# An MoE block on one core: where the first expert's second weight is loaded, and in what pieces

## The chip, the cores and the metric

The kernel runs on 1 core of one Trainium2 chip. The metric is the device time of one execution in microseconds (us). A program's time is a little longer than the span of its profile, which runs from the first instruction to the last.

## The reference

One layer of a streaming encoder on 256 tokens of width 1024, all in float32:

```python
u = rmsnorm(h, norm_mix); proj = u @ w_in
h = h + concat([rwkv7_mix(...), gla_mix(...)]) @ w_out
u = rmsnorm(h, norm_ffn)
h = h + moe(u, w_router, b_router, w1, b1, w2, b2)   # top 4 of 32 experts
u = rmsnorm(h, norm_ple)
h = h + sigmoid(u @ w_ple_gate) * (p @ w_ple)
return rmsnorm(h, norm_final)

# one expert, for the tokens that chose it
hgl = xb @ w1[e] + b1[e]                             # w1[e]: 1024 x 2048
act = (clip(hgl[:, 1024:]) + 1) * swiglu(min(hgl[:, :1024], 7))
y = (act @ w2[e] + b2[e]) * gate                     # w2[e]: 1024 x 1024
```

With float32 weights an expert has 8 MB of w1 and 4 MB of w2; all 32 are read, 402 million bytes.

## The kernel before, in words

**Stages.** First the mixer: projections with w_in, then the RWKV-7 heads (chunked, with triangular solves in five levels) and the GLA heads, then the product with w_out, to which x is added, and the router. Then a loop over the 32 experts, in pairs (an even and an odd one), each with up to 64 tokens at a time. A last part does the gated per-layer embedding and the final norm.

**Engines.** Every engine runs its own hand-written program in order; they meet at semaphores. SP (`@block.sync`) issues nearly all DMAs in the order in which they are written, so a wait of SP holds up all loads behind it. ScalarE issues two: p and w_ple, behind its wait for pos_ps 3 in the router.

**Weight buffers.** `RING` has 12 slots of 1 MB. In the expert loop `W1B[0]` (even experts) are four chunks of 2 MB in slots 0 to 7, `W1B[1]` (odd experts) four chunks in LG, KA, BU and BKV, `W2B` two chunks in slots 8, 9 and 10, 11. In the text "even 1" is chunk 1 of W1B[0], "odd 2" chunk 2 of W1B[1]. During the mixer the same memory holds other things, so a chunk can be loaded only once these are read. Slots 10 and 11 hold columns of w_in for the GLA gate (the last product with them signals gg_ps 2) and then WU (with WM and U0), REFF and GTS of the RWKV heads; slots 8 and 9 hold GLA operands until go_ps 2.

**SP's order around the change (L345 to L402).** Expert 0's even 0 is loaded early, then w_out in pieces and the norm rows. After go_ps 2 come four pieces of W2B[0], 1024 columns (0.5 MB) each; SP waits for each to land before it issues the next (L368 to L373). After wu_ps 2 come the two halves of x again (L374 to L377): XB was overwritten in the mixer, and x is needed for the residual. The second half waits for the landing of the first, since both count on x_in. Then odd 0 and even 1, odd 3 behind bv_ok, W2B[1] (`load_w2(0, 1)`) behind o_ps 3, the rows of b1 behind ovar 3, even 3 behind wg_used, odd 1 behind yt_ps 4, even 2 behind wout_used, odd 2 behind lg_ps 4. Then `stream` loads the chunks of later experts, each behind the PE's last read of the chunk that it replaces (w1_used, w2_used).

**Who waits for x.** VectorE adds x to the first half of the w_out product at L1113, behind `x_in` 48; PE's transposes of the sum (`turned`, L1821) wait for that, and through them the router and expert 0.

**PE in the loop.** `w1_stage(i)` multiplies the gathered tokens by the four chunks of w1. `w2_stage(i)` gathers the next expert's tokens, turns the hidden values (L1987), scatters the sum of the expert before (`scatter`, with OHGT and YS), then multiplies by the two chunks of w2; between them it turns the next one-hot matrix back (`turn_back`, L1971). For the last expert `w2_stage` calls `turn_back` first and gathers nothing.

Of the kernel before, what the change touches and what calls it, by code (L numbers as in the profile page):

```python
# [76 lines left out]
def hybrid_block(nc, x, p, norm_mix, w_in, shift_mu, rw_w0, rw_w2, rw_a0, rw_a2, rw_g2, rw_kk, rw_ka, rw_rk,  # L77
# [8 lines left out]
    with ExitStack() as ctx:  # L86
# [90 lines left out]
        WU = slot(10).rearrange("p (w t h d) -> p w t h d", w=2, t=TT, h=NH)  # L177
        WM, U0 = (slot(10)[:, 1024 * i:1024 * (i + 1)].rearrange("p (t c) -> p t c", t=TT) for i in range(2))
        REFF = slot(11)[:, 0:1024].rearrange("p (t h w) -> p t h w", t=TT, h=HP)
        GTS = slot(11)[:, 1024:2048].rearrange("p (c h w) -> p c h w", c=2, h=HP)  # L180
# [127 lines left out]
        def _(sp):  # L308
# [56 lines left out]
            for r, src in enumerate((rw_gn_w, rw_gn_b)):  # L365
                sp.dma_start(GNWB[:, r, :], src[0].partition_broadcast(P)).then_inc(rows_in, 16)
            sp.wait_ge(go_ps, 2)
            for n in range(4):  # L368
                if n:
                    sp.wait_ge(landed_2[0], 16 * n)  # L370
                cs = slice(1024 * n, 1024 * (n + 1))
                sp.dma_start(W2B[0][:, cs], w2_v[0, 0, 0][:, cs]).then_inc(landed_2[0], 16)
            sp.wait_ge(landed_2[0], 64)  # L373
            sp.wait_ge(wu_ps, 2)  # L374
# [3 lines left out]
            sp.wait_ge(reff_ps, 1)  # L378
            sp.wait_ge(y_gla, 1)
            load_w1(1, 1, 0)  # L380
            load_w1(0, 0, 1)
            sp.wait_ge(bv_ok, 1)
            load_w1(1, 1, 3)
            sp.wait_ge(o_ps, 3)
            load_w2(0, 1)
# [5 lines left out]
            load_w1(1, 1, 1)  # L391
            sp.wait_ge(wout_used, 1)
            load_w1(0, 0, 2)
            sp.wait_ge(lg_ps, 4)
            load_w1(1, 1, 2)
# [907 lines left out]
        def _(pe):  # L1303
# [640 lines left out]
            def w1_stage(i, h, odd, start=START, ple=None, middle=None):  # L1944
# [6 lines left out]
                for k in range(KC):  # L1951
                    if k == 4 and middle:
                        middle()
                    if k % 2 == 0:
                        pe.wait_ge(on[k // 2], h * 16 + 16)
                    w = W1B[odd][k // 2][:, 2048 * (k % 2):2048 * (k % 2 + 1)]
                    for half in range(2):
                        if ple is not None and k == 0 and half == 1:
                            pe.wait_ge(pt_ok, 2 * ple + 2)
                        mm(bank(4 + half)[0:64, :], XG[:, k, :], w[:, 512 * half:512 * (half + 1)], k == 0, k == KC - 1, True)  # L1960
                        ins = mm(bank(4 + half)[64:128, :], XG[:, k, :], w[:, FF + 512 * half:FF + 512 * (half + 1)], k == 0, k == KC - 1, True)
                        if k == KC - 1 and half == 0:
                            ins.then_inc(h0_ps, 1)
                    if k % 2:
                        ins.then_inc(w1_used, 1)
# [8 lines left out]
            def w2_stage(i, h, odd, last=False, ple=None, held=0, halves=False):  # L1974

                if last:
                    turn_back(i, 6)
                else:
# [11 lines left out]
                pe.wait_ge(ys_ok, i + 1)  # L1990
                scatter(scattered)
                for k in range(KC):
# [10 lines left out]
                    if k % 4 == 0:  # L2003
                        pe.wait_ge(act_ok, i * 2 + (k // 4 + 1))
                        pe.wait_ge(landed_2[k // 4], h * 32 + 16 * (odd + 1) + (0 if k else 48))
# [19 lines left out]
            def pair(h, nb, ple=False, last=False, after=False):  # L2025

                for odd in range(2):
                    for b in range(nb):
# [4 lines left out]
                        if last and odd and ends:  # L2033
                            return
                        if ends:
                            w1_stage(i + 1, h + odd, 1 - odd, 0 if last else START, odd if ple else None)
                        else:
                            w1_stage(i + 1, h, odd)
# [68 lines left out]
```

## Time and profile before

| what | us |
|---|---|
| median of 3 runs (lowest, highest) | 1153.5 (1153.19, 1154.71) |
| the profiled execution | 1154.12 |
| its span | 1152.3 |
| PE busy in the span | 1095.2 (95%) |
| VectorE, ScalarE, GpSimd busy | 317.8, 197.2, 54.6 |
| bytes moved | 432.26 MB, 375 GB/s over the span |

Times in the rows are microseconds from the start of the span. PE is the matmul engine, PEld its weight loads, DVE VectorE, ACT ScalarE, POOL GpSimd; SPq is SP's queue of instructions, which issues DMAs. L372 is line 372 of the kernel; nearly all matmuls stand at L1305, the line of a helper. "a<-b" says that a is written from b; `ring`, `lg`, `ka`, `bu`, `bkv`, `xb` are the buffers named above, `in_w_dram` is w1 or w2 in memory. A number in brackets is the idle time of the engine ahead of the instruction, with what ended it. A DMA's "time to landing" runs from its issue on SP to its completion, so it holds the wait behind earlier DMAs too. A busy PE is not a PE at its peak.

### The profile page before, as it was taken

The numbers are of one execution on the slowest core, as the hardware profiler recorded it, in microseconds if no ns is written. First come the engines' busy times: TensorE is split into PE (matmuls) and PEld (weight loads), VectorE is DVE, ScalarE is ACT, GpSimd is POOL, SyncE is SP. The second block draws the span as 40 slices with busy tenths as digits, with TensorE's granted clock in tenths as the row PEclk, the third lists the DMA queues.
The fourth block names the chain that finished last, engine by engine and source line by source line (L and its number), as shares of the span: only waits on it lengthen the run. The fifth ranks groups of instructions, "written<-read, shape, count | busy, mean of one in ns | idle before, by whom it ended". The sixth has DMA issues, their size and how long they took to land.

```text
span 1152.3 us, 16178 instructions
## 1 busy us (share of the span) xinstructions
PE 1095.2 (95%) x6390; PEld 481.0 (42%) x6392; DVE 317.8 (28%) x742; ACT 197.2 (17%) x384; POOL 54.6 (5%) x104
## 2 busy tenths in 40 slices
PE   8999999999999999999999999999999999999997
PEld 7877776333333333333333333333333333333334
DVE  2364564322222222222221222222222222222223
ACT  3233322212111111111111101111111111111124
POOL 8004220000000000000000000000000000000000
PEclk9999999999999999999999999999999999999999
DMA  9712349999999999999999999999999999999971
GB/s 338 243 44 77 94 162 431 420 428 428 429 428 428 428 428 428 428 428 429 428 428 427 428 427 428 428 429 428 428 428 428 430 428 428 428 429 428 427 312 38
DMA packets 42929, 432.26 MB, mean 375 GB/s; under 512 B 5588, under 2 KB 9032, under 8 KB 17800
## 3 DMA queue, kind: packets, MB, share of 16 engines
q1 hardware_dynamic: 42184, 430.11, 89.3%
q10 hardware_dynamic: 704, 1.58, 0.4%
q8 instruction: 29, 0.48, 0.2%
q14 instruction: 12, 0.10, 0.0%
HBM read 430.62 MB, written 1.05 MB: 375 GB/s over the span
## 4 chain that ended last, share of the span: by engine, by line
PE 56%; DMA 41%; issue 1%; ACT 1%; DVE 1%; SPq 0%; DVEq 0%; ACTq 0%
PE ps L1305 52%; DMA ring<-in_w_dram 32%; DMA ka<-in_w_dram 5%; DMA bkv<-in_w_dram 3%; PE ps L1987 1%; PE ps L1893 1%; PE ps L1971 0%; DMA xb<-in_x_dram 0%; PE ps L1821 0%; PE ps L1441 0%; ACT bu L689 0%; SPq L320 0%; SPq L317 0%; PE ps L1594 0%; DVE t L1021 0%
## 5 line engine op out<-in xcount | busy, mean ns | idle before, releaser
L1305 PE MATMUL ps<-ring,ay 128*64 128x512 f32 x1024 | 241.9, 616 | 32.9 <-DMA ring<-in_w_dram 31.9
L1305 PE MATMUL ps<-ring,gqk 128*64 128x512 f32 x1024 | 224.4, 596 | 5.4 <-DMA ring<-in_w_dram 5.2
L1217 DVE COPY t<-ps 128x512 f32<-128x512 f32 x32 | 22.1, 692 | 494.5 <-PE ps L1305 494.5
L1305 PEld LDWEIGHTS ps<-ring,ay 128*64 128x64 f32 x1024 | 70.8, 140 | 179.4 <-issue 130.4
L1305 PEld LDWEIGHTS ps<-ring,gqk 128*64 128x64 f32 x1024 | 73.7, 138 | 152.9 <-issue 144.5
L1305 PE MATMUL ps<-ring,bu 128*128 128x256 f32 (+1 forms) x256 | 88.7, 494 | 0.3 <-DVE bu L1271 0.3
L795 ACT ACTIVATE t<-ps 128x512 f32<-128x512 f32 x32 | 19.1, 598 | 382.4 <-PE ps L1305 382.4
L1305 PE MATMUL ps<-bu,ring 128*128 128x256 f32 (+2 forms) x352 | 68.2, 360 | 1.2 <-DVE bu L873 1.2
L1305 PE MATMUL ps<-yb,ohgt 64*128 64x512 f32 x264 | 65.6, 615 | 0.8 <-ACT yb L810 0.8
L1305 PEld LDWEIGHTS ps<-bu,ring 128*128 128x128 f32 (+1 forms) x352 | 58.7, 186 | 10.4 <-DMA ring<-in_w_in_dram 1.4
L1305 PEld LDWEIGHTS ps<-ring,bu 128*128 128x128 f32 x256 | 46.7, 190 | 32.3 <-issue 28.8
L1305 PE MATMUL ps<-lg,gqk 128*64 128x512 f32 x256 | 57.8, 593 | 1.9 <-DMA ka<-in_w_dram 1.9
L1305 PE MATMUL ps<-xb,oh 128*64 128x512 f32 x248 | 58.5, 592 | 0.9 <-DVE oh L1175 0.9
L1305 PE MATMUL ps<-bkv,gqk 128*64 128x512 f32 x256 | 57.7, 592 | 1.2 <-DMA bkv<-in_w_dram 1.2
L1222 DVE TENSOR_TENSOR t<-ps,gqk 128x512 f32<-128x512 f32 x64 | 44.0, 688 | 53.3 <-PE ps L1987 53.2
L1305 PE MATMUL ps<-bu,gqk 128*64 128x512 f32 x256 | 57.7, 593 | 0.7 <-DMA bu<-in_w_dram 0.7
L1305 PE MATMUL ps<-ka,gqk 128*64 128x512 f32 x256 | 57.6, 592 | 0.0
L1181 DVE TENSOR_TENSOR gqk<-ps,vc 128x512 f32<-128x512 f32 x31 | 21.5, 692 | 116.7 <-PE ps L1893 116.7
L802 ACT ACTIVATE t<-ay 128x256 f32<-128x256 f32 x64 | 26.6, 416 | 89.7 <-DVE ay L1227 89.7
L810 ACT ACTIVATE yb<-ps 128x512 f32<-128x512 f32 x32 | 19.1, 597 | 123.5 <-PE ps L1305 123.5
L1987 PEld LDWEIGHTS ps<-id,t 128*128 128x128 f32 x256 | 27.5, 141 | 25.4 <-issue 25.1
L1987 PE MATMUL ps<-id,t 128*128 128x128 f32 x256 | 35.1, 280 | 0.0
(370 smaller groups left out, 780.6 us busy)
## 6 DMA issues: line engine op xcount, KB each, us to landing
ring<-in_w_dram SPq DMA_DIRECT2D x126, 2048.0 KB, 24.9
lg<-in_w_dram SPq DMA_DIRECT2D x16, 2048.0 KB, 25.8
bkv<-in_w_dram SPq DMA_DIRECT2D x16, 2048.0 KB, 30.3
ka<-in_w_dram SPq DMA_DIRECT2D x16, 2048.0 KB, 27.3
bu<-in_w_dram SPq DMA_DIRECT2D x16, 2048.0 KB, 28.7
ring<-in_w_in_dram SPq DMA_DIRECT2D x5, 2048.0 KB, 19.8
ring<-in_w_out_dram SPq DMA_DIRECT2D x8, 512.0 KB, 3.7
ring<-in_w_ple_gate_dram SPq DMA_DIRECT2D x4, 1024.0 KB, 26.8
```

What stands on the lines that cost most here:

```text
L795: act.activation(HS[:, 0:512].rearrange("p (j q) -> p j q", j=4), bank(4).rearrange("p (q j) -> p j q", j=4), ACT.Copy).then_inc(hs0, 1)
L802: act.activation(SIG[:, 4 * g:4 * g + 4], GLU[:, 4 * g:4 * g + 4], ACT.Sigmoid, scale=1.702).then_inc(sig_ok, 1)
L810: act.activation(YS, bank(7), ACT.Copy).then_inc(ys_ok, 1)
L1181: dve.tensor_tensor(XG.rearrange("p (h q) s -> p q h s", h=2), bank(6).rearrange("p (q h s) -> p q h s", q=4, h=2), col("norm_ffn", 0, 8). ...
L1217: dve.tensor_copy(HS[:, 512:1024].rearrange("p (j q) -> p j q", j=4), bank(5).rearrange("p (q j) -> p j q", j=4)).then_inc(hs1, 1)
L1222: dve.tensor_tensor(TP[:, cs].rearrange("p c (g s) -> p c g s", g=2), bank(4 + g).rearrange("p (c g s) -> p c g s", c=4, g=2), B1T[:, :, b ...
L1305: return pe.matmul(out_, lhs, rhs, start=start, stop=stop, skip_group_check=shared)
L1893: ins = pe.transpose(bank(6)[:, P * q:P * (q + 1)], paired(XGR, q), ID[:, :])
L1987: ins = pe.transpose(bank(4 + c // 4)[:, P * (c % 4):P * (c % 4 + 1)], HS[:, P * c:P * (c + 1)], ID[:, :])
```

## The change

WU, WM, U0, REFF and GTS move out of slots 10 and 11 into XB, T34 and AY, so that W2B[1] is free after gg_ps 2. W2B[1] of expert 0 is loaded there, in four pieces like W2B[0], which follows. Odd 0, even 1 and odd 3 come next, and the two halves of x behind them (XB now holds WU until reff_ps 1 and o_ps 2). Odd 2 is loaded in two halves, the first behind odd 1. For the last expert, `scatter` and `turn_back` are called inside `w1_stage`, ahead of its chunks 1 and 2.

```diff
--- before.py
+++ after.py
@@ -174,10 +174,10 @@
         SG = slot(9)[:, 512:1280].rearrange("p (c q w) -> p c q w", c=3, q=2)
         KLT = slot(9)[:, 1280:1792].rearrange("p (t h w) -> p t h w", t=TT, h=2)
         GLT = [slot(5)[:, 512 * i:512 * (i + 1)] for i in range(4)]
-        WU = slot(10).rearrange("p (w t h d) -> p w t h d", w=2, t=TT, h=NH)
-        WM, U0 = (slot(10)[:, 1024 * i:1024 * (i + 1)].rearrange("p (t c) -> p t c", t=TT) for i in range(2))
-        REFF = slot(11)[:, 0:1024].rearrange("p (t h w) -> p t h w", t=TT, h=HP)
-        GTS = slot(11)[:, 1024:2048].rearrange("p (c h w) -> p c h w", c=2, h=HP)
+        WU = XB[:, :].rearrange("p (w t h d) -> p w t h d", w=2, t=TT, h=NH)
+        WM, U0 = (XB[:, 1024 * i:1024 * (i + 1)].rearrange("p (t c) -> p t c", t=TT) for i in range(2))
+        REFF = T34[:, 1024:2048].rearrange("p (t h w) -> p t h w", t=TT, h=HP)
+        GTS = AY[:, 0:1024].rearrange("p (c h w) -> p c h w", c=2, h=HP)
         HS_ = T34[:, 0:768].rearrange("p (c w) -> p c w", c=3)
         SRW = BK[:, 0:768].rearrange("p (c h w) -> p c h w", c=3, h=HP)
         GSQ = T34[:, 1024:2048]
@@ -364,35 +364,40 @@
             sp.wait_ge(mat_ps, 8)
             for r, src in enumerate((rw_gn_w, rw_gn_b)):
                 sp.dma_start(GNWB[:, r, :], src[0].partition_broadcast(P)).then_inc(rows_in, 16)
+            def in_pieces(dst, src, signal):
+
+                for n in range(4):
+                    if n:
+                        sp.wait_ge(signal, 16 * n)
+                    cs = slice(1024 * n, 1024 * (n + 1))
+                    sp.dma_start(dst[:, cs], src[:, cs]).then_inc(signal, 16)
+                sp.wait_ge(signal, 64)
+
+            sp.wait_ge(gg_ps, 2)
+            in_pieces(W2B[1], w2_v[0, 0, 1], landed_2[1])
             sp.wait_ge(go_ps, 2)
-            for n in range(4):
-                if n:
-                    sp.wait_ge(landed_2[0], 16 * n)
-                cs = slice(1024 * n, 1024 * (n + 1))
-                sp.dma_start(W2B[0][:, cs], w2_v[0, 0, 0][:, cs]).then_inc(landed_2[0], 16)
-            sp.wait_ge(landed_2[0], 64)
-            sp.wait_ge(wu_ps, 2)
+            in_pieces(W2B[0], w2_v[0, 0, 0], landed_2[0])
+            sp.wait_ge(y_gla, 1)
+            load_w1(1, 1, 0)
+            sp.wait_ge(bv_ok, 1)
+            sp.wait_ge(reff_ps, 1)
+            sp.wait_ge(o_ps, 2)
+            load_w1(0, 0, 1)
+            load_w1(1, 1, 3)
             for t in range(TT):
                 sp.wait_ge(x_in, 16 * (t + 1))
                 sp.dma_start(XB3[:, t, :], x[0, P * t:P * (t + 1), :]).then_inc(x_in, 16)
-            sp.wait_ge(reff_ps, 1)
-            sp.wait_ge(y_gla, 1)
-            load_w1(1, 1, 0)
-            load_w1(0, 0, 1)
-            sp.wait_ge(bv_ok, 1)
-            load_w1(1, 1, 3)
-            sp.wait_ge(o_ps, 3)
-            load_w2(0, 1)
             sp.wait_ge(ovar, 3)
             sp.dma_start(B1R, b1[0].rearrange("e (q n) -> (e q) n", n=512)).then_inc(b1_in, 16)
             sp.wait_ge(wg_used, 1)
             load_w1(0, 0, 3)
             sp.wait_ge(yt_ps, 4)
             load_w1(1, 1, 1)
+            sp.dma_start(W1B[1][2][:, 0:2048], w1_v[0, 1, 2][:, 0:2048]).then_inc(landed_o[2], 16)
             sp.wait_ge(wout_used, 1)
             load_w1(0, 0, 2)
             sp.wait_ge(lg_ps, 4)
-            load_w1(1, 1, 2)
+            sp.dma_start(W1B[1][2][:, 2048:4096], w1_v[0, 1, 2][:, 2048:4096]).then_inc(landed_o[2], 16)
 
             def stream(nb):
 
@@ -1941,7 +1946,7 @@
                     ins = mm(bank(6 - t), PT[:, k, P * t:P * (t + 1)], PLW[:, k, 512 * half:512 * (half + 1)], k == 0, k == 1)
                 ins.then_inc(pw_ps, 1)
 
-            def w1_stage(i, h, odd, start=START, ple=None, middle=None):
+            def w1_stage(i, h, odd, start=START, ple=None, middle=None, final=False):
 
                 pe.wait_ge(xg_ok, i + 1)
                 pe.wait_ge(t_ok, i * 2 + 1)
@@ -1951,8 +1956,13 @@
                 for k in range(KC):
                     if k == 4 and middle:
                         middle()
+                    if k == 2 and final:
+                        pe.wait_ge(ys_ok, i + 1)
+                        scatter(scattered)
+                    if k == 4 and final:
+                        turn_back(i, 6)
                     if k % 2 == 0:
-                        pe.wait_ge(on[k // 2], h * 16 + 16)
+                        pe.wait_ge(on[k // 2], h * 16 + (32 if odd and k == 4 else 16))
                     w = W1B[odd][k // 2][:, 2048 * (k % 2):2048 * (k % 2 + 1)]
                     for half in range(2):
                         if ple is not None and k == 0 and half == 1:
@@ -1973,9 +1983,7 @@
 
             def w2_stage(i, h, odd, last=False, ple=None, held=0, halves=False):
 
-                if last:
-                    turn_back(i, 6)
-                else:
+                if not last:
                     pe.wait_ge(oh_ok, i + 3)
                     if held:
                         pe.wait_ge(pt_ok, held)
@@ -1987,8 +1995,9 @@
                     ins = pe.transpose(bank(4 + c // 4)[:, P * (c % 4):P * (c % 4 + 1)], HS[:, P * c:P * (c + 1)], ID[:, :])
                     if c % 4 == 3:
                         ins.then_inc(t_ps, 1)
-                pe.wait_ge(ys_ok, i + 1)
-                scatter(scattered)
+                if not last:
+                    pe.wait_ge(ys_ok, i + 1)
+                    scatter(scattered)
                 for k in range(KC):
                     if k == 4 and not last:
                         pe.wait_ge(t_ok, i * 2 + 3)
@@ -2002,7 +2011,7 @@
                             ins.then_inc(pt_ps, 1)
                     if k % 4 == 0:
                         pe.wait_ge(act_ok, i * 2 + (k // 4 + 1))
-                        pe.wait_ge(landed_2[k // 4], h * 32 + 16 * (odd + 1) + (0 if k else 48))
+                        pe.wait_ge(landed_2[k // 4], h * 32 + 16 * (odd + 1) + 48)
                     if k == 6 and halves:
                         pe.wait_ge(w2_end, 32)
                     w = W2B[k // 4][:, 1024 * (k % 4):1024 * (k % 4 + 1)]
@@ -2032,10 +2041,11 @@
                                  3 if ple and odd and b == 0 else 5 if after and not odd and b == 0 else 0, last and odd)
                         if last and odd and ends:
                             return
+                        final = last and i + 2 == NE * nb
                         if ends:
-                            w1_stage(i + 1, h + odd, 1 - odd, 0 if last else START, odd if ple else None)
+                            w1_stage(i + 1, h + odd, 1 - odd, 0 if last else START, odd if ple else None, final=final)
                         else:
-                            w1_stage(i + 1, h, odd)
+                            w1_stage(i + 1, h, odd, final=final)
 
             def experts(nb):
                 with pe.Fori(0, PLP) as h:
```

## Rows read from the trace of the kernel before

**Rows 1.** The page's slices: GB/s moved in 40 equal slices of 28.8 us.
```profile
GB/s 338 243 44 77 94 162 431 420 428 428 429 428 428 428 428 428 428 428 429 428 428 427 428 427 428 428 429 428 428 428 428 430 428 428 428 429 428 427 312 38
```

**Rows 2.** The page's chain that ended last: share of the span by engine.
```profile
PE 56%; DMA 41%; issue 1%; ACT 1%; DVE 1%; SPq 0%; DVEq 0%; ACTq 0%
```

**Rows 3.** Busy time by stretch; the last columns are granted clock, DMA share, GB/s.
```profile
133.40:146.80 13.40, 12.90 (x347) 10.91 (x343) 7.18 (x15) 5.26 (x9) 8.03 (x6) 1.00 0.01 4
170.20:208.50 38.30, 37.93 (x197) 24.40 (x198) 16.43 (x57) 8.80 (x23) 0.00 (x0) 1.00 1.01 426
228.30:334.50 106.20, 105.94 (x506) 38.43 (x505) 25.31 (x64) 17.99 (x32) 0.00 (x0) 1.00 1.01 428
334.50:1059.20 724.70, 685.16 (x3192) 246.12 (x3190) 162.36 (x409) 91.77 (x188) 0.00 (x0) 0.99 1.01 428
```

**Rows 4.** Timeline of SP's DMA issues: start, us, line, buffers, how many.
```profile
146.85 12.20 SPq L372 DMA_DIRECT2D ring<-in_w_dram  x4
162.89 4.19 SPq L377 DMA_DIRECT2D xb<-in_x_dram  x2
...
168.55 0.69 SPq L320 DMA_DIRECT2D ring<-in_w_dram  x1
174.21 0.33 SPq L387 DMA_DIRECT2D t<-in_b_dram  x1
178.79 0.33 SPq L317 DMA_DIRECT2D ring<-in_w_dram  x1
...
228.33 4.75 SPq L320 DMA_DIRECT2D ring<-in_w_dram  x2
```

**Rows 5.** DMA issues from 42, 84, 115, 146, 162, 168.5, 174, 228 us: median to landing.
```profile
ring<-in_w_dram SPq DMA_DIRECT2D x1, 2048.0 KB, 7.9
...
ring<-in_w_out_dram SPq DMA_DIRECT2D x3, 512.0 KB, 3.1
...
ring<-in_w_out_dram SPq DMA_DIRECT2D x3, 512.0 KB, 4.1
...
ring<-in_w_dram SPq DMA_DIRECT2D x4, 512.0 KB, 4.0
...
xb<-in_x_dram SPq DMA_DIRECT2D x2, 512.0 KB, 3.7
...
ring<-in_w_dram SPq DMA_DIRECT2D x1, 2048.0 KB, 22.5
...
t<-in_b_dram SPq DMA_DIRECT2D x1, 256.0 KB, 17.5
...
ring<-in_w_dram SPq DMA_DIRECT2D x1, 2048.0 KB, 12.4
```

**Rows 6.** Timeline of ScalarE: the copy behind gg_ps 2.
```profile
140.13 0.60 ACT L700 ACTIVATE lg<-ps 128x512 f32<-128x512 f32 x1 [4.86 <-PE ps L1305]
```

**Rows 7.** Timelines of VectorE and PE: the first add of x, and the turns behind it.
```profile
186.18 1.23 DVE L1113 TENSOR_TENSOR xb<-ps,xb 128x1024 f32<-128x1024 f32 x1 [3.01 <-PE ps L1305]
...
189.34 1.11 PE L1821 MATMUL ps<-id,xb 128*128 128x128 f32 x8
```

**Rows 8.** Timeline of PE in the loop, and the stretch's row with clock 0.50.
```profile
446.46 5.35 PE L1305 MATMUL ps<-ring,ay 128*64 128x512 f32 x16 [2.47 <-DMA ring<-in_w_dram]
...
447.30:450.70 3.40, 3.40 (x10) 0.97 (x8) 0.00 (x0) 0.00 (x0) 0.00 (x0) 0.50 1.00 424
```

**Rows 9.** Timeline of PE at the last expert: chunks 2, 3, turn, scatter, second weight.
```profile
1093.57 3.65 PE L1305 MATMUL ps<-bu,gqk 128*64 128x512 f32 x16 [0.69 <-DMA bu<-in_w_dram]
1098.46 3.65 PE L1305 MATMUL ps<-bkv,gqk 128*64 128x512 f32 x16 [1.24 <-DMA bkv<-in_w_dram]
...
1102.04 0.44 PE L1971 MATMUL ps<-id,ohg 128*128 128x128 f32 x2
...
1103.49 1.99 PE L1305 MATMUL ps<-yb,ohgt 64*128 64x512 f32 x8
...
1105.41 0.20 PEld L1305 LDWEIGHTS ps<-ring,ay 128*64 128x64 f32 x4 [0.76 <-DVE ay L1235]
```

## The prediction

> **What bounds it now.** I read the page's slices first. After 173 us every slice shows the transfer engines full at about 428 GB/s, but slices 3 to 6 (58 to 173 us) move only 44 to 162 GB/s [rows 1]. PE is shown busy nearly everywhere, yet the chain that ended last gives 41% to DMAs, nearly all into the weight buffers [rows 2]. The table by stretch sharpens this: 4 GB/s between 133.4 and 146.8 us, but 426 GB/s from 170.2 to 208.5 and 428 from 228.3 to 1059.2 us [rows 3]. So once the weight stream runs, the end is a sum of bytes over 428 GB/s: a 2 MB chunk (2.097 million bytes) takes 4.9 us, and whatever makes the queue later at about 240 us makes the end later by as much. PE is no bound there: from 228.3 us it does four experts in 106.2 us, 26.5 each, while an expert's six chunks take 29.4, so it uses up its lead and then waits for chunks. Time can be won only where the queue is empty, ahead of 170 us, and only if the stream is then further on.
>
> **The queue's state before.** SP issues the four pieces of W2B[0] from 146.85 us, x from 162.89, then 2 MB chunks, W2B[1] among them at 168.55, and b1 at 174.21 [rows 4]. W2B[1] lands 22.5 us after its issue, at 191.1; b1, issued 5.7 us later, needs 17.5 us and lands just behind it, at 191.7 [rows 5]: transfers of this queue land in the order of issue. The first second-weight chunk of expert 1 is issued at 228.33 and lands 12.4 us later, at 240.7 [rows 4, 5]. Between 191.1 and 240.7, so in **49.6 us**, the queues carry b1, the chunks even 3, odd 1, even 2, odd 2, then p and w_ple, the four even chunks of expert 2 and that chunk. This list is my yardstick.
>
> **The change in SP's order, step by step.**
>
> 1. The wait for gg_ps 2 ends when the gate product ends; ScalarE's copy of it starts at 140.13 [rows 6]. The pieces of W2B[1] start there, into an idle queue.
>
> 2. Eight pieces now run one behind the other. A piece of 0.5 MB took 4.0 us in W2B[0]'s own loads, x's same-sized halves 3.7 us at 163 to 170 us, w_out's pieces 3.1 us at 84 to 94 and 4.1 us at 115 to 127 [rows 5]. I take 4.0 us for six and 3.7 for the last two, which fall in x's stretch: 24.0 + 7.4 = 31.4 us, so W2B[0] has landed at 171.5 instead of 162.9. The ends are 8 x 3.1 = 24.8 and 8 x 4.1 = 32.8 us; I lean on W2B[0]'s and x's rows because they lie in the same stretch. Behind these waits on SP stand all later loads, since SP waits for each piece itself.
>
> 3. Odd 0, even 1 and odd 3 are issued at once: SP had passed y_gla, bv_ok, reff_ps and even o_ps 3 by 168.55 before [rows 4]. The first chunk into an idle queue took 7.9 us [rows 5], the next two 4.9 each: 171.5 + 7.9 + 9.8 = 189.2.
>
> 4. **x now stands behind 6 MB.** Its first half follows at 1.2 us (0.524 MB at 428 GB/s): 190.4. SP waits for that landing before it issues the second half, which starts on an empty queue and takes 3.7 us: 194.1. Behind that wait stand b1 (issued at 174.21 before), even 3 (178.79), odd 1 and odd 2's new first half [rows 4]; b1 and even 3 come out 12 to 17 us later, and the queue is empty between the two halves of x. Odd 2's first half has nobody who waits for it before expert 1.
>
> 5. From x's landing the list that is left is exactly the yardstick's: W2B[1] is in, odd 2's halves add up to the same chunk. So the queue stands at 194.1 where it stood at 191.1: **3.0 us late**, and expert 1's chunk lands at 194.1 + 49.6 = 243.7.
>
> 6. PE. VectorE adds x at 186.18 before (1.23 us), and PE turns the result at 189.34, 1.9 us after that add ended [rows 7]. With x at 194.1 the add is 7.9 us late and PE 6.0 us. PE stands still for these 6 us. In the loop an idle of 2.47 us was followed by a clock of 0.50 of full speed (1.2 GHz), and 16 matmuls took 5.35 us [rows 8] where the same sixteen take 3.65 [rows 9]: I add 1.7, PE is 7.7 us late. Bounds are 6.0 (no fall) and 9.4 (two). Does that empty the queue later? The chunk issued at 228.33 would go out at 236.0 and, needing 7.9 us on an empty queue, land no earlier than 243.9. The queue's own 243.7 is nearly the same; I take 243.9, so **+3.2 us**.
>
> 7. The buffers moved into XB, T34 and AY change no operation and no wait: what they held has been read earlier on the same engine or behind a wait that stands already (the wu products follow the last read of AYF and of Y_). Cost nothing; if I overlooked a wait it would fall on PE, which step 6 has within 0.2 us of the queue. The added issues on SP (four pieces for one chunk, two halves for one) cost 0.33 us each, beside waits of microseconds [rows 4].
>
> 8. The last expert. The scatter (1.99 us) and the turn (0.44 us) go from behind the last W1 chunk to between its chunks. There PE idles 0.69 and 1.24 us [rows 9], so 2.43 us go into 1.93 us of idle: up to 0.5 us late at the last chunk. Behind it the turn's 0.44 us is given back; the scatter's is not, since PE waited for VectorE's activation there anyway (0.76 us, [rows 9]). Net +0.1, bounds -0.4 and +0.5.
>
> **Sum.** 3.2 + 0.1 = +3.3 us. The profiled execution took 1154.1 us (its span 1152.3 and 1.8 around it), so 1157.4; it lies 0.6 above the median of the runs shown, and against that median 1153.5 it is **1156.8**. A measurement of this kernel tells 0.2%, some 2.3 us, from no change.
>
> **Rivals.** *Quick pieces, faster.* If pieces in the idle queue take the 3.1 us of 84 to 94 us [rows 5], W2B[0] is in at 164.9, x at 187.5, PE only just waits, and the queue stands 3.6 us ahead: 1150.0. For it speaks that w_out's pieces have the same size and the same empty queue; against it, that all groups after 115 us took 3.7 us or more [rows 5]. It decides from 3.6 us a piece on, where 8 x 0.37 us make up the 3.0. The Trainium skill's page "DMA: Bandwidth & Descriptors" (section on the anatomy of one DMA) fits a transfer as 2.0 us plus its bytes at 436 GB/s, measured for DMAs that GpSimd issues. For 0.5 MB that is an estimated 3.2 us, 25.6 for eight, and an end at some 1151; W2B[0]'s rows differ from it, with 4.0 [rows 5]. This case has a chance of 10%.
>
> *No change.* Pieces of 3.4 to 3.9 us, or a queue that starts sooner on the three chunks, leave the stream within 2.3 us of its old place: about 1153.5. Chance 27%.
>
> *Slow pieces or a dry queue, slower by more.* At 4.1 us a piece everything stands 1.4 us later still, 1158.2; with PE at half clock for twice as long its releases come 1.7 us later and the queue runs dry ahead of them, 1158.5; both give 1159.9. It is on the slower side, with 18%; the forecast itself has 42%.
>
> *x is not behind the chunks.* Were x to overtake them, it would be in at about 179, PE would not wait, the gap of step 4 would vanish, and the list would begin at 171.5 + 7.9 + 9.8 + 2.4 = 191.6, 0.5 us late: 1154.1. b1's landing behind W2B[1] [rows 5] speaks against it: 3%, counted with no change.
>
> **Numbers.** Slower by over 0.2%: 42 + 18 = 60%. Within: 27 + 3 = 30%. Faster: 10%. The range goes from most of the quick pieces, 1150.5, to the slow ones with both costs, 1159.9, and 1.1 above for a piece or two that take longer than the median of their group.
>
> **What would show it.** Right: SP's wait for x's first half ends near 190 us, the add at L1113 starts near 194 instead of 186.18, PE has a gap of about 6 us ahead of L1821 with a granted clock of 0.50 behind it, even 3 is issued near 191 instead of 178.79, and from 200 us the GB/s row is 428 as before while every event of the loop stands 3 us later. Wrong: pieces near 3.1 us, x landed before 189, or a queue that shows idle time after 215 us. Then the sum is off by eight times what the pieces differ, in that direction.

## The result and the profile after

The changed kernel takes **1161.9 us** (median of 9 runs, 1158.7 to 1168.6), against 1153.5 before: a ratio of 1.0068 with an interval of 1.0055 to 1.0080, some 8 us slower. Slower was forecast, but by 3.3 us and inside 1150.5 to 1161.0; the measured time lies outside that range, at more than twice the cost. The nine runs spread over 10 us, those of before over 3; the slowest has the lowest granted clock over its span, 0.976 against 0.982 to 0.988 in the others, so the profile need not show what every execution did. The profiled execution of after took 1162.7 us with a span of 1160.9, 8.6 us more than the span of before.

The page's slices of GB/s and its chain, after:

```profile
GB/s 337 239 46 74 112 129 351 423 407 430 427 429 428 428 429 427 430 428 430 428 427 430 426 429 426 430 427 428 430 426 430 427 429 428 428 430 426 430 318 38
...
PE 59%; DMA 38%; issue 1%; DVE 1%; ACT 1%; SPq 0%; DVEq 0%; ACTq 0%
```

Against [rows 1], slice 7 (from 174 us) gives 351 instead of 431, and slice 9 (from 232 us) 407 instead of 428. Behind that the stream is the same. So the loss lies ahead of 260 us. By stretch (the last columns are granted clock, DMA share, GB/s; compare [rows 3]):

```profile
140.40:173.40 33.00, 30.47 (x662) 23.46 (x662) 19.53 (x35) 10.46 (x20) 7.59 (x6) 1.00 0.42 130
...
191.80:193.50 1.70, 0.00 (x0) 0.00 (x0) 0.00 (x0) 0.00 (x0) 0.00 (x0) 1.00 0.02 10
193.50:196.70 3.20, 0.00 (x0) 0.00 (x0) 0.00 (x0) 0.00 (x0) 0.00 (x0) 0.62 0.74 264
196.70:217.90 21.20, 19.56 (x136) 15.15 (x138) 10.67 (x46) 6.76 (x18) 0.00 (x0) 0.90 0.99 410
217.90:238.50 20.60, 19.61 (x94) 6.87 (x90) 5.63 (x15) 3.90 (x7) 0.00 (x0) 1.00 1.02 428
...
247.90:340.00 92.10, 91.91 (x440) 33.48 (x438) 21.07 (x53) 15.10 (x27) 0.00 (x0) 1.00 1.01 428
```

The eight pieces take 33.0 us at 130 GB/s. From 191.8 to 193.5 us the queue is empty (10 GB/s), and it comes back at 264. In the two stretches from 191.8 to 196.7 no compute engine does anything: all stand behind x. From 217.9 to 238.5 us, when expert 1's second-weight chunk is issued, the queue moves 428 GB/s, so it does not run dry behind PE. SP's issues, and from the view of DMA issues the time to landing of the pieces, odd 0, even 1, odd 3, the two halves of x, even 3 and expert 1's second-weight chunk (compare [rows 4, 5]):

```profile
140.42 29.32 SPq L373 DMA_DIRECT2D ring<-in_w_dram  x8
173.44 0.33 SPq L317 DMA_DIRECT2D lg<-in_w_dram  x1
...
174.77 18.62 SPq L389 DMA_DIRECT2D xb<-in_x_dram  x2
193.44 0.43 SPq L391 DMA_DIRECT2D t<-in_b_dram  x1
193.91 0.43 SPq L317 DMA_DIRECT2D ring<-in_w_dram  x1
...
238.50 4.75 SPq L320 DMA_DIRECT2D ring<-in_w_dram  x2
```

```profile
ring<-in_w_dram SPq DMA_DIRECT2D x8, 512.0 KB, 4.1
...
lg<-in_w_dram SPq DMA_DIRECT2D x1, 2048.0 KB, 7.6
...
ring<-in_w_dram SPq DMA_DIRECT2D x1, 2048.0 KB, 12.1
bkv<-in_w_dram SPq DMA_DIRECT2D x1, 2048.0 KB, 17.6
...
xb<-in_x_dram SPq DMA_DIRECT2D x1, 512.0 KB, 18.3
...
xb<-in_x_dram SPq DMA_DIRECT2D x1, 512.0 KB, 3.6
...
ring<-in_w_dram SPq DMA_DIRECT2D x1, 2048.0 KB, 9.9
...
ring<-in_w_dram SPq DMA_DIRECT2D x1, 2048.0 KB, 9.4
```

The two halves of x are issued at 174.77 and 193.07 (the chain's start of the second), so x is in at 193.07 + 3.64 = 196.7, where W2B[1] was in at 191.1 before. Expert 1's chunk lands at 238.50 + 9.4 = 247.9 instead of 240.7: **7.2 us late**. The stop for x is in VectorE's and PE's timelines (compare [rows 7]), and the granted clock of 0.50 (1.2 GHz), which begins in the midst of the stop, in the row of the stretch:

```profile
196.73 1.23 DVE L1118 TENSOR_TENSOR xb<-ps,xb 128x1024 f32<-128x1024 f32 x1 [11.91 <-DMA xb<-in_x_dram]
```

```profile
198.01 1.98 PE L1826 MATMUL ps<-id,xb 128*128 128x128 f32 x8 [6.85 <-DVE xb L1118]
```

```profile
194.20:201.00 6.80, 2.99 (x11) 2.78 (x12) 2.58 (x4) 2.45 (x6) 0.00 (x0) 0.50 0.96 363
```

From that chunk's landing to the landing of the last W1 chunk before takes 857.7 us and after 857.6 (1105.5 - 247.9): nothing changes in the stream. The rest arises at the last expert: from there to the end it is 53.9 us before (1152.3 - 1098.4) and 55.4 after. So 8.6 is 7.2 ahead of the stream, -0.1 in it and 1.5 behind it.

### The profile page after: what moved, and what is told of

Same layout as the page of the kernel before. It is cut to its first block, busy times and chain, and to the rows that moved or that the text cites. A ratio compares the mean times of both kernels' runs of the same rounds, so it can differ in the third digit from the quotient of the medians.

```text
span 1160.9 us, 16199 instructions
## 1 busy us (share of the span) xinstructions
PE 1097.6 (95%) x6392; PEld 493.4 (42%) x6392; DVE 317.6 (27%) x742; ACT 196.9 (17%) x384; POOL 54.4 (5%) x104
## 4 chain that ended last, share of the span: by engine, by line
PE 59%; DMA 38%; issue 1%; DVE 1%; ACT 1%; SPq 0%; DVEq 0%; ACTq 0%
PE ps L1310 55%; DMA ring<-in_w_dram 36%; DMA xb<-in_x_dram 2%; PE ps L1995 1%; PE ps L1898 1%; PE ps L1981 1%; PE ps L1826 0%; PE ps L1446 0%; SPq L317 0%; ACT bu L694 0%; SPq L320 0%; PE ps L1599 0%; DVE xb L1118 0%; DVE ka L869 0%; PE ps L1485 0%
## 5 line engine op out<-in xcount | busy, mean ns | idle before, releaser
L1310 PEld LDWEIGHTS ps<-ring,gqk 128*64 128x64 f32 x1024 | 76.2, 137 | 147.3 <-issue 140.2
L1310 PE MATMUL ps<-bu,ring 128*128 128x256 f32 x288 | 64.7, 387 | 1.2 <-DVE bu L878 1.2
L1310 PEld LDWEIGHTS ps<-ring,bu 128*128 128x128 f32 x256 | 47.2, 192 | 32.5 <-issue 28.8
L1310 PEld LDWEIGHTS ps<-bu,ring 128*128 128x128 f32 x288 | 55.7, 194 | 9.5 <-DMA ring<-in_w_in_dram 1.4
L1310 PEld LDWEIGHTS ps<-lg,gqk 128*64 128x64 f32 x256 | 19.8, 140 | 40.8 <-issue 34.9
```

The source lines that it names most:

```text
L1310: return pe.matmul(out_, lhs, rhs, start=start, stop=stop, skip_group_check=shared)
```

## The experiments

Fourteen kernels ran, each beside runs of the kernel before on the same chip, with 4 to 12 runs of its own in the comparison; ratios are against before. The table gives, from each profile, when the last piece, x and expert 1's second-weight chunk had landed.

| kernel | pieces in | x in | expert 1's W2 | span | median | ratio, interval |
|---|---|---|---|---|---|---|
| before | 162.9 | 170.2 | 240.7 | 1152.3 | 1153.5 | |
| after | 173.4 | 196.7 | 247.9 | 1160.9 | 1161.9 | 1.0068 [1.0055, 1.0080] |
| e1_at_once | 154.5 | 183.7 | 242.7 | 1156.2 | 1158.3 | 1.0043 [1.0029, 1.0057] |
| e2_x_first | 172.7 | 180.1 | 244.3 | 1157.3 | 1158.6 | 1.0047 [1.0032, 1.0063] |
| e3_last_expert | 164.5 | 172.1 | 243.1 | 1155.5 | 1154.2 | 1.0001 [0.9992, 1.0009] |
| e4_buffers | 161.8 | 169.7 | 240.9 | 1152.2 | 1153.9 | 1.0000 [0.9991, 1.0008] |
| e5_second_at_once | 165.0 | 184.8 | 244.2 | 1155.6 | 1157.3 | 1.0021 [1.0002, 1.0039] |
| e6_one_mb | 159.6 | 182.7 | 238.6 | 1152.4 | 1153.4 | 0.9988 [0.9975, 1.0000] |
| e7_one_mb_x_first | 159.1 | 169.7 | 238.0 | 1150.6 | 1152.7 | 0.9987 [0.9975, 1.0000] |
| e8_before_at_once | 154.3 | 162.0 | 244.0 | 1156.8 | 1157.2 | 1.0021 [1.0011, 1.0030] |
| e9_x_together | 172.2 | 193.2 | 249.2 | 1163.8 | 1159.3 | 1.0043 [1.0028, 1.0057] |
| e10_one_mb_together | 159.3 | 170.1 | 237.9 | 1152.6 | 1152.1 | 0.9985 [0.9975, 0.9994] |
| e11_before_one_mb | 156.1 | 163.1 | 237.9 | 1149.5 | 1154.3 | 1.0008 [0.9994, 1.0021] |
| e12_small_pieces | 180.2 | 203.4 | 255.2 | 1167.0 | 1168.2 | 1.0129 [1.0113, 1.0144] |
| e13_old_tail | 173.3 | 196.5 | 247.7 | 1158.7 | 1160.7 | 1.0060 [1.0047, 1.0073] |
| e14_all_but_tail | 159.5 | 169.1 | 242.1 | 1153.5 | 1151.5 | 0.9977 [0.9966, 0.9989] |

In all sixteen profiles it is 857.2 to 858.9 us from expert 1's chunk to the last W1 chunk, so what comes before that chunk decides, and 53.7 to 57.1 us from there to the end. One profile fixes such a landing to about 2 us only: e3_last_expert loads as before does and has that chunk 2.4 us later, and the first piece starts between 145.0 and 148.4 us in the five profiles that load as before does or only split the pieces otherwise, between 138.4 and 141.0 in the other eleven. After and e13_old_tail, which load alike, agree (247.9 and 247.7).

**The parts that cost nothing on the kernel before.** There, the last expert's move alone and the moved buffers alone:

```diff
+                    if k == 2 and final:
+                        pe.wait_ge(ys_ok, i + 1)
+                        scatter(scattered)
+                    if k == 4 and final:
+                        turn_back(i, 6)
...
```

> The kernel before with only the last expert's scatter and turn moved. Theory: within 0.5 us of the kernel before, or 1.5 us slower in executions whose clock falls during the last second-weight product, because PE has an idle of 1.5 us there instead of the scatter. Rival (the move is worth something or costs several us by itself): over 2 us either way.

```diff
-        WU = slot(10).rearrange("p (w t h d) -> p w t h d", w=2, t=TT, h=NH)
+        WU = XB[:, :].rearrange("p (w t h d) -> p w t h d", w=2, t=TT, h=NH)
...
-        GTS = slot(11)[:, 1024:2048].rearrange("p (c h w) -> p c h w", c=2, h=HP)
+        GTS = AY[:, 0:1024].rearrange("p (c h w) -> p c h w", c=2, h=HP)
...
```

> The kernel before with only WU, WM, U0, REFF and GTS in XB, T34 and AY, and x's reload behind reff_ps 1 and o_ps 2 instead of wu_ps 2. Theory: these waits end by 163 us, where the last piece of W2B[0] lands, so nothing moves by more than 0.5 us: 1153 to 1154. Rival (operands in the new places are slower, or a wait is missed): PE's stretch from 151 to 166 us is longer and the end 2 us or more later.

Both came out at before's time, as expected. What is slower is in the loads. Odd 2's two halves have no run of their own.

**All pieces without waits.**

```diff
-                    if n:
-                        sp.wait_ge(signal, 16 * n)
...
-                sp.wait_ge(signal, 64)
```

> The changed kernel, but the eight pieces of W2B are issued without waiting for one another. Theory (the 33.0 us of eight pieces one behind the other make the weight queue and x late): W2B[0] has landed near 155 instead of 173.4, x near 181, so the add of x starts at about 186 again with no stop of PE ahead of it, the queue is ahead, and the end is set by PE's releases: the second-weight chunk issued at 228.3 lands 7.9 to 9.4 us later, at 236 to 238 instead of 240.7 before. That gives 3 to 4.5 us less than before, 1149 to 1151. Rival (the cost is in the moved buffers, the order of x, or the last expert, and the pieces are beside the point): stays within 2 us of the changed kernel, 1160 to 1163.

A miss: 1158.3, only 3.6 us under after (2.9 by the ratios). The pieces are in 19 us earlier, but PE then stands for 2.92 us in the midst of the burst, with nothing shown that it waits for:

```profile
150.54 0.64 PE L1307 MATMUL ps<-bkv 64*64 64x64 f32 x31
154.10 0.27 PE L1307 MATMUL ps<-bkv 64*64 64x64 f32 x1 [2.92 <-issue]
```

Two later stretches of the same kernel, in the columns of [rows 3]:

```profile
203.20:210.00 6.80, 6.80 (x30) 5.47 (x31) 3.12 (x18) 2.41 (x4) 0.00 (x0) 0.50 0.98 401
...
206.30:214.50 8.20, 8.20 (x36) 3.89 (x37) 2.12 (x11) 1.06 (x3) 0.00 (x0) 0.78 0.70 261
```

PE is 2.95 us late at the turns of x (192.3 instead of 189.3) and 5.1 at the start of the first expert (208.9 instead of 203.7), with a clock of 0.50 between them, and the queue now runs low behind PE: 261 GB/s from 206.3 to 214.5 us. The bound has moved from the queue to PE.

**x ahead of the three chunks**, with pieces as in after.

```diff
+            sp.wait_ge(reff_ps, 1)
+            sp.wait_ge(o_ps, 2)
+            for t in range(TT):
+                sp.wait_ge(x_in, 16 * (t + 1))
+                sp.dma_start(XB3[:, t, :], x[0, P * t:P * (t + 1), :]).then_inc(x_in, 16)
             sp.wait_ge(y_gla, 1)
             load_w1(1, 1, 0)
...
             load_w1(1, 1, 3)
-            for t in range(TT):
...
```

> The changed kernel with the two halves of x ahead of odd 0, even 1 and odd 3, pieces as they are. Theory (the late queue itself sets the end, PE's stop adds little): x in at about 181, no stop of PE at the add, but the three chunks only start behind it; the list of loads ends at about 246.4 instead of 247.9 at expert 1's second weight: 1.5 us less than the changed kernel, about 1160. Rival (PE's stop of 8.7 us with its half clock is the cost, the queue only follows): some 7 us less, 1153 to 1155.

The time, 1158.6, is nearer to the theory than to the rival. PE no longer stops for x (it turns at 189.3, as before), and yet 5 of the 8 us stay: the queue is still late, since the pieces end at 172.7 and the halves of x are two more serial loads. So the stop for x was not what set after's end; the queue was.

**The size of the pieces.** If the queue is the bound, the pieces' serial time must come out at the end one for one. Pieces of 1 MB, then (on the first chunk alone) of 0.25 MB:

```diff
-                for n in range(4):
+                for n in range(2):
...
-                    cs = slice(1024 * n, 1024 * (n + 1))
+                    cs = slice(2048 * n, 2048 * (n + 1))
...
```

> The kernel after with pieces of 1 MB in place of 0.5 MB: four loads that wait for each other, of about 5.3 us each by the rows of after (4.1 us for 0.5 MB, 7.6 us for 2 MB on an empty queue), so 21 us instead of 33.0, in near 161.7. Theory 1 (the pieces' serial time sets the queue's order): the list ends some 10 us earlier, TensorE's release takes over as the bound, 1150 to 1152 us, and TensorE does not stop for x. Theory 2 (each part of the stretch that runs faster costs TensorE as much): 1155 to 1158 us. A time at or above 1160 would say that the pieces' serial time was not what made after slower.

```diff
+                m = 8 if signal is landed_2[1] else 4
+                w = 4096 // m
-                for n in range(4):
+                for n in range(m):
...
+                    cs = slice(w * n, w * (n + 1))
...
```

> The kernel after with the first chunk (W2B[1]) in eight serial pieces of 0.25 MB instead of four of 0.5 MB; the second stays at 0.5 MB. A load of 0.25 MB alone takes 3.6 to 3.9 us by the halves of x, so eight take about 30 us in place of 16.2. Theory 1 (every us of the serial pieces moves the end by one us): 13 to 14 us later than after, 1174 to 1176 us. Rival (part of the pieces' time is hidden behind TensorE): 1164 to 1172.

Times to landing in the views of DMA issues of the two:

```profile
ring<-in_w_dram SPq DMA_DIRECT2D x4, 1024.0 KB, 5.1
```

```profile
ring<-in_w_dram SPq DMA_DIRECT2D x8, 256.0 KB, 2.7
```

And the stretch of e6 in which PE releases the first expert's buffers:

```profile
209.50:212.50 3.00, 3.00 (x16) 0.84 (x12) 0.00 (x0) 0.00 (x0) 0.00 (x0) 1.00 0.69 175
```

With 1 MB the four loads take 20.4 us and are in 13.8 us earlier; the time falls by 9.2 us (the ratio from 1.0068 to 0.9988), not by 13.8, because from 209 us on PE bounds it: the chunk issued at 209.49, when PE releases its buffer, meets an empty queue, which moves 175 GB/s for 3 us. So 1153.4 lies between the ranges of the two theories, 1.4 us above the first. With 0.25 MB the eight took 24.5 us from the first issue to the last landing (median 2.7, mean 3.1) in place of 16.1. That expectation was worked from the wrong row, since the halves of x are of 0.5 MB [rows 5]; the size I forecast is a miss, the rule is not: pieces in 6.8 us later than after (8.3 more, started 1.7 earlier), x in 6.7 later, expert 1's chunk 7.3 later, and the end 7.0 later by the ratios (1.0129 against 1.0068).

**Between the two bounds.** 1 MB pieces with x first, then with its halves issued together; and after itself with the halves together:

```diff
+            sp.wait_ge(x_in, 16)
             for t in range(TT):
-                sp.wait_ge(x_in, 16 * (t + 1))
                 sp.dma_start(XB3[:, t, :], x[0, P * t:P * (t + 1), :]).then_inc(x_in, 16)
```

> As the one before (pieces of 1 MB), with the two halves of x ahead of the three W1 chunks. Theory 1: x is in near 169 us, some 7 us are spent at a low rate on its two serial halves, the list ends some 3 us later than with x behind, still about TensorE's release: 1151 to 1154 us. Theory 2: 1155 to 1158 us.

> Pieces of 1 MB, x ahead of the three W1 chunks, and both halves of x issued together. The list of loads ends some 3 us earlier than with x in two serial halves. Theory 1 (with pieces of 1 MB the queue is no longer the bound, TensorE's release of the first expert's chunks is): no gain over the same kernel with serial halves, 1151 to 1154 us. Rival (the queue is still the bound): 2 to 3 us less than that kernel's 1152.7, 1149.5 to 1150.7.

> The kernel after with the wait between the two halves of x taken out, so that both are issued together behind the three W1 chunks. Theory 1 (the queue's order sets the end, and its draining around x is part of what the forecast left out): the second half lands within 1 us of the first, near 193.7 us instead of 196.7; the queue doesn't run empty before chunk even 3; expert 1's second weight lands 3 to 4.5 us earlier than in after, 1157.5 to 1159 us. Rival (the end is set by TensorE's own path, or the stop for x costs nothing): 1160.5 to 1162.

With 1 MB pieces, neither x's place nor its serial halves matter any more (0.9988, 0.9987, 0.9985): the queue waits for PE. In after the halves together give 2.6 us back by the medians: 1159.3, just above what Theory 1 gave and under the rival's range; the intervals of the two kernels just touch (1.0028 to 1.0057, 1.0055 to 1.0080). In that profile they land at 191.5 and 193.2 us, b1 and even 3 no longer queue behind x's wait, and even 3 is in at 198.7 instead of 203.8. The profiled execution itself was a long one (span 1163.8): its clock was 0.50 for 10.2 us from 207.4 and the queue ran dry behind PE, 33 GB/s from 216 to 221 us, so its late chunk in the table is PE's doing.

**What stops PE in a burst.** Only the second chunk's pieces at once; then the kernel before with its four pieces at once, and the same with two serial pieces of 1 MB:

```diff
...
-            in_pieces(W2B[0], w2_v[0, 0, 0], landed_2[0])
+            in_pieces(W2B[0], w2_v[0, 0, 0], landed_2[0], wait=False)
```

> The kernel after with its first four pieces (W2B[1]) waiting for each other as before and the other four (W2B[0]) issued together, without waits. In the trace of after the eight pieces end at 173.4 us; here they should end near 164.5, x be in near 184 (before TensorE asks for it) and the list of loads end some 9 to 12 us earlier than in after, so that TensorE's release of the first expert's chunks sets the start of expert 1's second weight. Theory 1 (only the queue's order was late): 1150 to 1152 us. Theory 2 (a burst at full rate also holds TensorE up, as when all eight pieces went at once, where it stood 2.9 us at 151 us): a stop of 2 to 3 us between 156 and 165 us, the queue dry behind TensorE, 1155 to 1158 us.

```diff
             for n in range(4):
-                if n:
-                    sp.wait_ge(landed_2[0], 16 * n)
```

> The kernel before with its four pieces of W2B[0] issued together, without waits: 2 MB in 7.5 us from 146.9 us instead of 15.3 us. Nothing behind it is issued earlier, since x waits for TensorE at 162.9 us. Theory 2 (a burst delays TensorE, of whose instructions a 16 KB packet is read at 150 us in every trace): TensorE stands 1 to 3 us with nothing shown that it waits for, between 147 and 155 us, all later steps are that much later, 1154.5 to 1156.5 us. Theory 1 (a burst costs TensorE nothing; the stop seen when all eight went at once has another cause): no stop, 1153 to 1154 us.

```diff
-            for n in range(4):
+            for n in range(2):
...
-                cs = slice(1024 * n, 1024 * (n + 1))
+                cs = slice(2048 * n, 2048 * (n + 1))
...
```

> The kernel before with its first second-weight chunk in two pieces of 1 MB that wait for each other, in place of four of 0.5 MB: 10.2 us instead of 15.3, at 205 GB/s instead of 130. Theory 1 (TensorE was held up by the depth of the burst: four pieces at once made it stand 2.75 us at 151 us): one piece in flight, so no stop there, and 1153 to 1154.5 us, as before. Rival (whatever makes these loads faster or earlier costs TensorE time): a stop of 1 to 3 us between 148 and 158 us, 1155 to 1157.5.

PE's timelines at the same instruction in e8 and in e11:

```profile
153.81 0.27 PE L1303 MATMUL ps<-bkv 64*64 64x64 f32 x1 [2.75 <-issue]
```

```profile
152.44 0.27 PE L1305 MATMUL ps<-bkv 64*64 64x64 f32 x1 [0.58 <-issue]
```

And at the same instruction in after and in e13_old_tail, where each piece of 0.5 MB waits for the one ahead of it:

```profile
154.33 0.27 PE L1310 MATMUL ps<-bkv 64*64 64x64 f32 x1 [1.10 <-issue]
```

```profile
155.22 0.27 PE L1310 MATMUL ps<-bkv 64*64 64x64 f32 x1 [1.38 <-issue]
```

Taking three waits out of before makes it 2.4 us slower by the ratio, in Theory 2's direction and 0.7 us above its range, although W2B[0] and x are in 8 us sooner (x is issued at 154.3, not held to 162.9 as the expectation said). PE stands for 2.75 us, and b1, which SP issues behind ovar 3, goes out 2.66 us later than before; in the profile a clock of 0.50 for 10.2 us from 202.5 adds to that. With one piece of 1 MB under way the stop is 0.58 us and the time is before's, in Theory 1's range. With four of 0.5 MB issued together 10 us later, in e5, PE stops at another place, for 1.21 us at 163.4, less than expected; the time, 1157.3, is Theory 2's, but a clock of 0.50 for 10.2 us from 202 is part of it.

So loads issued together go with the two long stops, 2.75 and 2.92 us, but they are neither needed nor enough for one. With single loads under way PE stood for 1.10 us in after, 1.38 in e13, 0.86 in e5, twice some 0.65 in e9 and 0.35 in e2, and not at all in before or e6; the first four pieces of e1, issued together at 138.4, gave no stop of over 0.3 us. A likely reason: each trace holds a few 16 KB packets of instructions. From 142.5 to 153.5 us, before reads two of them, e8 one:

```profile
q8 instruction: 2, 0.03, 1.2%
```

```profile
q8 instruction: 1, 0.02, 0.5%
```

In e8 that packet was read at 151.39, 9.2 us behind the one ahead of it, where before has 6.3 us (143.7 to 150.1). In all ten stops of more than 0.3 us between 138 and 175 us that no wait explains (in after, e1, e2, e5, e8, e9, e11 and e13) PE goes on 2.2 to 2.4 us after the start of such a packet: in e1 the packet is at 151.72 and PE goes on at 154.10. The Trainium skill, page "Runtime: NRT & Kernel Launch", section on instruction fetch mechanics, says that a sequencer reads its program in blocks of 16 KiB over a DMA queue of its own, and that crossing a block is mostly hidden. The traces agree on the packets; if these are the crossings, all of them are hidden in this stretch in eight of the sixteen profiles, and in the eight named one or two are not. Which engine a packet belongs to isn't shown, though the expectation of e8 took it for TensorE's, and no run delayed a packet alone, so this cause is the likely one, not a proven one.

**The last expert in after.** Back in the old order, first in after, then in e10:

```diff
-                    if k == 2 and final:
-                        pe.wait_ge(ys_ok, i + 1)
-                        scatter(scattered)
-                    if k == 4 and final:
-                        turn_back(i, 6)
...
```

> The kernel after with the last expert as in the kernel before (turn back and scatter at the head of the last second-weight stage). In after's trace expert 1's second weight is 7.2 us late and the span 8.6 us longer; the other 1.5 us arise behind the last W1 chunk, where the clock fell for 3.4 us as the last second-weight stage began. Of ten traces, those with the old tail need 53.9 us from that chunk to the end (four traces), those with the new one 53.7 (four), 55.4 (four) or 57 (two). Theory 1 (the new tail costs about 1 us on average in a kernel whose queue runs as late as after's): 1160.3 to 1161.2 us, and 53.9 us behind the last chunk in the trace. Rival (it costs nothing on average, as on the kernel before): 1161.5 to 1162.5.

> Pieces of 1 MB, x ahead of the three W1 chunks with both halves issued together, and the last expert as in the kernel before: a candidate to be under both kernels. Theory 1 (the tail costs about 1 us on average): 1150.7 to 1151.6 us against 1152.1 with the new tail. Rival (it costs nothing): 1151.8 to 1152.6 us. Both put it under before by 0.1 to 0.2%.

PE's timeline at the last expert's fourth W1 chunk and second weight in after (compare [rows 9]), and the row of the stretch behind it:

```profile
1105.78 3.60 PE L1310 MATMUL ps<-bkv,gqk 128*64 128x512 f32 x16
...
1112.29 4.06 PE L1310 MATMUL ps<-ring,ay 128*64 128x512 f32 x10 [1.46 <-DVE ay L1240]
```

```profile
1112.40:1115.80 3.40, 3.40 (x10) 0.95 (x12) 1.79 (x5) 0.69 (x2) 0.00 (x0) 0.50 1.02 419
```

The same timeline in e13_old_tail:

```profile
1104.85 3.65 PE L1310 MATMUL ps<-bkv,gqk 128*64 128x512 f32 x16 [1.24 <-DMA bkv<-in_w_dram]
...
1109.89 1.99 PE L1310 MATMUL ps<-yb,ohgt 64*128 64x512 f32 x8
1111.81 4.51 PE L1310 MATMUL ps<-ring,ay 128*64 128x512 f32 x20
```

The scatter used to fill the time in which PE waits for VectorE's activation. With it gone PE idles 1.46 us there, and in after's profile the clock drops to half for 3.4 us, which costs 1.7. Of the ten profiles with the new order five lose the clock there (after, e1, e6, e9, e10), and three come to that place 1.7 us late (e2, e9, e10); of the six with the old order none does either. Against that stand 0.2 us of an earlier start. The old order takes 1.2 us off after's median and 0.6 off e10's (0.9 each by the ratios); both go the way and about the size that Theory 1 gave, but the intervals overlap (1.0060 [1.0047, 1.0073] against 1.0068 [1.0055, 1.0080]), and on before the move cost nothing. So about 1 us, not settled.

**A version under both.** e14_all_but_tail, with 1 MB pieces, x first and together, and the old last expert, is 0.23% under before (0.34% to 0.11%) and some 0.9% under after.

## Why the prediction was wrong

The direction and the mechanism held: serial pieces and the x behind 6 MB make the queue late, and the queue sets the end. The sum was short by 5 us, in four terms: steps 2 and 3 made the loads ahead of x too cheap, step 5 put the restart of an empty queue at nothing, and step 8 left out the clock.

- **Step 2, the price of a piece.** "I take 4.0 us for six and 3.7 for the last two", 31.4 us. They took 3.9 to 4.35, 33.0 in all: 1.6, and 0.3 for a later start. I had leaned on the rows nearest in time; W2B[0]'s own pieces, the same load, took 16.0 us for four, from 146.85 to x's issue at 162.89 [rows 4]: 32.0 for all eight. The upper end, 8 x 4.1 = 32.8, was the right value. The other fit, weighed among the rivals, erred more: by the Trainium skill's page "DMA: Bandwidth & Descriptors", section on the anatomy of one DMA, a DMA that GpSimd issues takes 2.0 us plus its bytes at 436 GB/s, an estimated 3.2 us for 0.5 MB where this trace, with loads that SP issues, has 4.1, and 4.4 for 1 MB where a run has 5.1.
- **Step 3.** Odd 0 took 7.6 and even 1 followed 4.9 later, as forecast, but odd 3 took 5.9: 1.0 more, less 0.3 for odd 0. With step 4 right (x's halves 1.2 and 3.6), x was in at 196.7 instead of 194.1, 2.6 late.
- **Step 5, the yardstick.** "the list that is left is exactly the yardstick's": the same chunks, but not the same start. Before, the list followed without a break behind W2B[1] at 426 GB/s [rows 3]; here even 3 starts into a queue that x's wait had emptied, and lands 6.45 us behind b1 (197.33 to 203.78) where a chunk in a running queue takes 4.9. That is 1.6: 51.2 us instead of 49.6. I had counted x's second half into an empty queue, and not that the chunk behind it starts empty too. With both halves issued together (e9) even 3 landed 4.9 us behind b1, and the median was 2.6 us lower.
- **Step 6.** The stop was 6.85 us where 6.0 was forecast, and the clock was 0.50 for 6.8 us from 194.2 on; PE was 10 us late. That the stop caused this fall isn't shown: e3, e4, e6 and e7 lost the clock for 6.8 to 10.2 us at 198 to 202 us without a stop for x. That PE would come no later than the queue (243.9 against 243.7, nearly a tie) was right in kind: the queue moved 428 GB/s up to the issue of expert 1's chunk, so the queue ended last. e2_x_first, without the stop, shows the same.
- **Step 7** was right: e4_buffers, ratio 1.0000.
- **Step 8.** "Net +0.1": the moves gave -0.2 as such, inside the bounds, but I overlooked that an idle PE may lose its clock, though step 6 had priced just that. 1.7 in the profiled execution, some 1 us on average.

In sum, 3.0 forecast for the queue, 2.6 for x's landing, 1.6 for the restart: 7.2; with the last expert, 8.6 in the profile. Of the rivals "slow pieces or a dry queue" came nearest, 2 us short with 1159.9, in part by luck: its slow pieces came, but its other half, a queue dry behind PE, did not (428 GB/s up to 238.5 us), and the restart and the last expert, which stood in its place, are in no rival.

## What to carry to other kernels

Price a chain of loads that wait for each other by the slowest of the like rows, and charge a start-up again wherever a wait lets the queue run empty, also to the load behind it. Where a queue bounds the end, a serial piece costs its full time, so make the pieces as large as the reason for them allows: in after 1 MB instead of 0.5 was worth 9 us, in the kernel before, with four pieces, nothing (1.0008). Look for the second bound before promising more: of the 14 us by which x was in earlier, 9 came out at the end, since PE's release of buffers then set it.

## What was unexpected of the hardware

- PE stops for up to 2.92 us beside DMAs though the profile shows no wait: 2.75 and 2.92 us with loads of 0.5 MB issued together, 0 to 1.38 with single loads of 0.5 MB, 0 and 0.58 with single loads of 1 MB.
- The time of a lone load rises by far less than its size: 3.1 us (mean) for 0.25 MB, 4.1 for 0.5, 5.1 for 1, 7.6 for 2.
- The clock near 200 us, in the router's stretch, differs from profile to profile: whole in three of the sixteen (before, e10, e11), 0.50 (1.2 GHz) for 6.8 to 17.1 us in the others, with a stop for x ahead of it or without. By stretch, in e11_before_one_mb it stayed whole (as in before), in e14_all_but_tail it was 0.50 for 10.2 us, and then the queue ran dry:

```profile
190.00:215.00 25.00, 24.67 (x164) 15.58 (x165) 8.83 (x44) 7.16 (x18) 0.00 (x0) 1.00 0.94 380
```

```profile
198.30:208.50 10.20, 9.98 (x40) 7.39 (x42) 3.21 (x18) 2.41 (x4) 0.00 (x0) 0.50 0.87 357
208.50:212.00 3.50, 3.50 (x18) 1.12 (x16) 0.00 (x0) 0.00 (x0) 0.00 (x0) 1.00 0.16 28
```

  Whether that costs time depends on how near PE's bound lies. Two kernels with before's loads, e4_buffers and e3_last_expert:

```profile
198.40:208.60 10.20, 10.20 (x42) 7.54 (x43) 3.22 (x19) 2.41 (x4) 0.00 (x0) 0.50 1.00 423
```

```profile
201.50:211.70 10.20, 10.20 (x40) 7.08 (x41) 3.21 (x18) 2.41 (x4) 0.00 (x0) 0.50 0.99 415
212.20:219.00 6.80, 6.80 (x34) 2.24 (x32) 0.00 (x0) 0.52 (x2) 0.00 (x0) 1.00 0.94 354
```

  In e4 it is hidden: its span is before's. In e3 the queue ran low behind it, 354 GB/s: W2B[1] landed 1.2 us later than before, expert 1's chunk 2.4. Where PE bounds, the runs spread more: 1149.9 to 1157.2 us for e11_before_one_mb, 1151.7 to 1155.4 for before beside it. That the spread comes from this clock is argued from these profiles, not tested; the start of the first piece, which differs by up to 3.4 us between profiles, is a rival.
